# Two-layer encoder trunk on eight cores: row vectors spread by TensorE instead of broadcast loads

### What does this kernel compute?

```python
def rms_norm(x, g):
    return x * rsqrt(mean(x * x, -1) + EPS) * g
def layer_norm(x, g, b):
    xc = x - mean(x, -1)
    return xc * rsqrt(mean(xc * xc, -1) + EPS) * g + b

def gmlp_spatial_gating(z_in, ln_g, ln_b, w_s, b_s):      # layer 0's token mixer
    z = gelu(z_in)
    u, v = z[..., :768], layer_norm(z[..., 768:], ln_g, ln_b)
    # blocks of 128 tokens, 4 groups of 192 columns; w_s causal by chunks of 64
    return u * (einsum('gts,bnsgc->bntgc', w, v) + b_s.T)

def memory_cross_attention(xq, mem, ln_mem, w_mem_kv, q_norm, k_norm):   # 4 heads of 64, 256 memory tokens
    q = rms_norm(heads(xq), q_norm)
    kv = rms_norm(mem, ln_mem) @ w_mem_kv
    k = rms_norm(heads(kv[..., :256]), k_norm)
    return softmax(q @ k.T / 8) @ heads(kv[..., 256:])

def reference(x, mem, positions, ...):                     # x 512 x 1024, two layers
    for i in range(2):
        h = rms_norm(x, ln_mix[i])
        if i == 0:
            proj = h @ a_w_in                              # 1024 x 1792
            tok, xq = gmlp_spatial_gating(proj[:, :1536], ...), proj[:, 1536:]
        else:
            proj = h @ b_w_in                              # q 768, k 192, v 192, xq 256
            q, k = rope(rms_norm(q, b_q_norm), positions), rope(rms_norm(k, b_k_norm), positions)
            tok = swa_gqa_sinks(q, k, v, b_sinks)          # window of two chunks, 12 heads on 3
        cross = memory_cross_attention(xq, mem, ...)
        x = x + concat([tok, cross]) @ w_out[i]
        h = rms_norm(x, ln_mlp[i])
        x = x + square(relu(h @ w_up[i])) @ w_down[i]      # 1024 x 4096 x 1024
    return x
```

### What was edited?

The row vectors are loaded as one line on one partition. TensorE multiplies the line with a line of ones, in four places, into free banks or free columns of banks, and VectorE (the first 1,024 columns) and ScalarE (the rest) copy the result to where the broadcast load had put it. Four filler matmuls go. Of the table only the columns before the mask are loaded to all partitions, the mask to the one that reads it; of the carried block's gate weights only the 64 partitions that are read. The square of the memory tokens moves from VectorE to ScalarE, the angles of the rotary embedding from the start to layer 0's down projection, and some small steps of layer norm and head norm change places. Of the four stores at the end ScalarE issues two.

```diff
-    order += [f"XT0_{i}" for i in range(4)]
+    order += [f"XT0_{i}" for i in range(4)] + ["RB_0"]
     for i in range(2):
...
                 piece(f"P0.{k}", [k], N)
-            order += ["XA_0", "XA_1"]
+            order += ["XA_0", "XA_1", "RB_1"]
             for k in range(SMALL_FIRST, KT, 2):
...
+        line_a = kmemT[:].rearrange("p h m -> p (h m)")[0:1, :]
+        line_b = work[0:1, WORK - (N_ROWS - 2 * N):]
+        ones_line = vmem[0:1, 0, 0:P]
+        row_parts = {"RB_0": [(0, N, 0)], "RB_1": [(N, N, 0)], "MS": [(2 * N, N // 2, N // 2), (3 * N, N_ROWS - 3 * N, N // 4)],
+                     "AS0": [(2 * N + N // 2, N // 2, N // 2)]}
         sat = [0]
...
             sem(n) for n in ("tabs_in", "x_in", "xa_in", "mem_in", "rows_in", "ws_in", "pos_in", "stored"))
+        mask_in, ones_line_set, more_rows_in = sem("mask_in"), sem("ones_line_set"), sem("more_rows_in")
...
             sem(n) for n in ("xt_hi", "hid_hi_done", "mix_hi_done", "mem_hi_done", "mem_lo_done"))
-        ones_set, fold_set, mem_squared, x_squared = (
-            sem(n) for n in ("ones_set", "fold_set", "mem_squared", "x_squared"))
+        ones_set, fold_set, mem_squares, mem_squared, x_squared = (
+            sem(n) for n in ("ones_set", "fold_set", "mem_squares", "mem_squared", "x_squared"))
         mem1_scaled = sem("mem1_scaled")
...
             return bank(name)
+        def copy_rows(copy, name):
+            b = bank(name)
+            for c, n, at in row_parts[name]:
+                dst = ln_rows[:, c:c + n] if c < R_BQ else rows[:, c - R_BQ:c - R_BQ + n]
+                ins = copy(dst, b[:, at:at + n])
+            return ins
...
+        def store(eng, e, i):
+            c = slice(i * N // 2, (i + 1) * N // 2)
+            eng.dma_start(out[:, e * N + c.start:e * N + c.stop], x3[e * CHUNK:(e + 1) * CHUNK, c]).then_inc(stored, 16)
         @block.sync
...
-            sp.dma_start(tabs[:], tabs_d).then_inc(tabs_in, 16)
+            all_rows = rows_d.unsqueeze(0)
+            sp.dma_start(tabs[:, 0:T_MASK], tabs_d[:, 0:T_MASK]).then_inc(tabs_in, 16)
             sp.dma_start(x[:], x_d).then_inc(x_in, 16)
             load_single(0, w_single[0])
+            sp.dma_start(line_a, all_rows[:, 0:2 * N]).then_inc(rows_in, 16)
             for h in range(1, FIRST):
...
             sp.dma_start(pos_i[:], pos_d).then_inc(pos_in, 16)
+            sp.dma_start(line_b, all_rows[:, 2 * N:]).then_inc(more_rows_in, 16)
             for i in range(FIRST // LOAD, 5):
...
                 load(i)
-            all_rows = rows_d.unsqueeze(0).broadcast_to([P, N_ROWS])
-            sp.dma_start(ln_rows, all_rows[:, 0:R_BQ]).then_inc(rows_in, 16)
-            sp.dma_start(rows[:], all_rows[:, R_BQ:]).then_inc(rows_in, 16)
+            sp.dma_start(mask[HD:HD + 1, :], tabs_d[HD:HD + 1, T_MASK:]).then_inc(mask_in, 16)
             sp.dma_start(ws_main, v3(ws_d[:, 0:GROUPS * P], GROUPS)).then_inc(ws_in, 16)
-            sp.dma_start(ws_a, v3(ws_d[:, GROUPS * P:], GROUPS)).then_inc(ws_in, 16)
+            sp.dma_start(ws_a[0:CHUNK], v3(ws_d[0:CHUNK, GROUPS * P:], GROUPS)).then_inc(ws_in, 16)
             for i in range(10, (NP - SINGLES) // LOAD):
...
                 sp.wait_ge(out_ready, i + 1)
-                c = slice(i * N // 2, (i + 1) * N // 2)
-                for e in range(2):
-                    sp.dma_start(out[:, e * N + c.start:e * N + c.stop],
-                                 x3[e * CHUNK:(e + 1) * CHUNK, c]).then_inc(stored, 16)
+                store(sp, 0, i)
             sp.wait_ge(stored, 64)
...
             pool.memset(ones[:], 1.0).then_inc(ones_set, 1)
+            pool.memset(ones_line, 1.0).then_inc(ones_line_set, 1)
...
             pool.wait_ge(x_squared, 3)
+            pool.wait_ge(sin_arg, 1)
+            pool.wait_ge(mask_in, 16)
             link(pool.memset(qT[HD:HD + 1, 0:QT, :], 1.0))
...
             release(act.activation(v0[:, N - XW:], ready("P1"), ACT.Gelu, scale=r_bc), "P1")
+            act.activation(mem_sq, memT[:], ACT.Square).then_inc(mem_squares, 1)
             a = slice(0, CHUNK)
...
             act.wait_ge(r_ready, 2)
+            def to_sbuf(dst, src):
+                return act.activation(dst, src, ACT.Copy)
+            ready("AS0")
+            copy_rows(to_sbuf, "AS0")
             release(act.activation(v0a[a, 0:N - XW], ready("AS0")[a, 0:N - XW], ACT.Gelu, scale=r_a[a, :]), "AS0")
...
             b = wait_turn(act, "MS")
+            copy_rows(to_sbuf, "MS")
             release(act.activation(mem_ms, b[:, 0:MT], ACT.Sqrt, bias=eps, scale=1.0 / D), "MS")
-            act.wait_ge(ln_stats, 2)
-            root(ln_sd[:, 0:1], ln_mv[:, 1:2], 1.0)
-            root(ln_sd[a, 1:2], lna_mv[a, 1:2], 1.0, CHUNK)
-            act.wait_ge(sums_ready, 1)
-            root(n0_ss[:, 0:XH], n0_ss[:, 0:XH], 1.0 / HD)
             act.wait_ge(mem_r_ready, 1)
...
                 release(act.activation(vmem[:, m, :], bank(name)[:, XW:], ACT.Identity, scale=mem_r[:, m:m + 1]), name)
+            act.wait_ge(ln_stats, 2)
+            root(ln_sd[:, 0:1], ln_mv[:, 1:2], 1.0)
+            root(ln_sd[a, 1:2], lna_mv[a, 1:2], 1.0, CHUNK)
+            act.wait_ge(sums_ready, 1)
+            root(n0_ss[:, 0:XH], n0_ss[:, 0:XH], 1.0 / HD)
             splits.through("P3.0")
...
             mean_square(ms, x[:], work[:, 2 * D:3 * D])
-            splits.through("DN0_0.6")
-            act.wait_ge(sin_arg, 1)
-            act.activation(trig[:], trig[:], ACT.Sin).then_inc(trig_done, 1)
             act.wait_ge(mem_squared, 1)
...
             ins.then_inc(mem1_scaled, 1)
+            splits.through("DN0_0.12")
+            act.wait_ge(sin_arg, 1)
+            act.activation(trig[:], trig[:], ACT.Sin).then_inc(trig_done, 1)
             splits.upto(N_SPLIT)
...
                 release(act.activation(hid1[:, KT * j:KT * (j + 1), :], v3(wait_turn(act, name), KT), ACT.Square), name)
+            for i in range(2):
+                act.wait_ge(out_ready, i + 1)
+                store(act, 1, i)
...
                 splits.upto(pieces)
+                if (what, i) in (("XT0", 3), ("XA", 1)):
+                    name = "RB_0" if what == "XT0" else "RB_1"
+                    wait_turn(dve, name)
+                    release(copy_rows(dve.tensor_copy, name), name)
             splits.upto(7)
-            angles(lambda: splits.upto(splits.next + 1))
             a = slice(0, CHUNK)
...
             dve.reciprocal(r_bc, ms).then_inc(r_ready, 1)
+            splits.upto(10)
             dve.wait_ge(root_done, 2)
...
-            link(dve.tensor_tensor(mem_sq, memT[:], memT[:], ALU.mult))
             mem_lo_part(0, range(2, KT))
...
             release(dve.tensor_copy(y_a[:, N - XW:], ready("A1", True)), "A1")
+            dve.wait_ge(mem_squares, 1)
             for n in (KT // 2, KT // 4, 1):
...
-            dve_read("P0")
-            dve_read("P1")
+            wait_read(dve, "P0")
+            wait_read(dve, "P1")
             layer_norm(v0, ln_st, ln_mv, P)
-            dve_read("AS0")
-            dve_read("AS1")
+            splits.through("P2.1")
+            wait_read(dve, "AS0")
+            wait_read(dve, "AS1")
             layer_norm(v0a, lna_st, lna_mv, CHUNK)
-            dve_read("MS")
+            wait_read(dve, "MS")
             dve.reciprocal(mem_r, mem_ms).then_inc(mem_r_ready, 1)
+            splits.through("P2.2")
+            dve.wait_ge(k_scaled, MT)
+            squares(km, sq_km, n0_ss[:, XH:], MT * XH)
+            splits.through("P2.3")
             dve.wait_ge(root_done, 4)
...
             link(dve.reciprocal(ln_r[a, 1:2], ln_sd[a, 1:2]))
-            dve.wait_ge(rows_in, 32)
+            wait_read(dve, "MS")
+            wait_read(dve, "AS0")
             head_scale(xq0, n0_ss[:, 0:XH], 5, n0_r[:, 0:XH], XH).then_inc(heads_ready, 1)
-            splits.through("P2.3")
-            dve.wait_ge(k_scaled, MT)
-            squares(km, sq_km, n0_ss[:, XH:], MT * XH)
+            splits.through("P3.0")
...
+            head_scale(km, n0_ss[:, XH:], 6, n0_r[:, XH:], MT * XH).then_inc(heads_ready, 1)
             centred(v0, ln_mv, P)
-            head_scale(km, n0_ss[:, XH:], 6, n0_r[:, XH:], MT * XH).then_inc(heads_ready, 1)
             splits.through("P3.1")
...
             hid_lo_part(PANELS - 1)
+            splits.through("DN0_0.3")
+            angles(lambda: splits.upto(splits.next + 1))
             splits.through("DN0_0.8")
...
+            def rows_to_all(name):
+                o = open_turn(name)
+                for c, n, at in row_parts[name]:
+                    line = line_a[:, c:c + n] if c < 2 * N else line_b[:, c - 2 * N:c - 2 * N + n]
+                    ins = pe.matmul(o[:, at:at + n], ones_line, line, start=True, stop=True)
+                return ins
             def keep_busy(name, src, n):
...
                 transpose_x(f"XT0_{i}", x, 2 * i, 2)
-            keep_busy("A0", x[:, 0:N], 1)
+            pe.wait_ge(ones_line_set, 1)
```

(11 more changed lines are left out.)

### What did one profiled run look like?

The page is one execution under the profiler, slowest core; times in us unless marked ns, Lnnn a source line. Parts: engine busy times, 40 slices in busy tenths (PEclk is TensorE's granted clock), DMA queues, the critical chain, the costliest instruction groups (busy, mean ns, idle before and its releaser), DMA issues.

```text
span 307.1 us, 3488 instructions; the slowest of 8 cores (301.7 to 307.1 us)
## 1 busy us (share of the span) xinstructions
PE 270.8 (88%) x1273; PEld 175.8 (57%) x1273; DVE 171.9 (56%) x278; ACT 156.6 (51%) x246; POOL 1.5 (1%) x7
## 2 busy tenths in 40 slices
PE   4799999898999999999999999987999999655562
PEld 4368668566788888888888845963333333111110
DVE  0689999989799999996999215264011000000001
ACT  2599982866798888899987033483100000000000
POOL 0000000000000000010000000000000000000000
PEclk9999999999999999999999999999999999999999
DMA  7999999999989999999999999999999999999951
GB/s 130 329 332 328 339 312 347 335 343 299 333 281 284 316 348 343 340 343 344 344 323 355 340 314 343 349 330 348 340 351 330 352 342 336 308 311 299 302 218 35
DMA packets 16080, 96.66 MB, mean 315 GB/s; under 512 B 1920, under 2 KB 2432, under 8 KB 5824
## 3 DMA queue, kind: packets, MB, share of 16 engines
q1 hardware_dynamic: 16064, 96.45, 95.1%
HBM read 96.18 MB, written 0.26 MB: 314 GB/s over the span
## 4 chain that ended last, share of the span: by engine, by line
PE 52%; DMA 24%; DVE 14%; SPq 4%; issue 2%; ACT 1%; DVEq 0%; ACTq 0%
DMA w_raw<-in_W 17%; PE bank L1272 11%; PE bank L1236 11%; PE bank L1238 10%; PE bank L1237 10%; DMA w_raw_late<-in_W 7%; DVE w_lo L521 4%; PE bank L1550 3%; SPq L554 2%; PE bank L1524 2%; PE bank L1482 1%; DVE hid_lo L885 1%; DVE work L975 1%; DVE work L981 1%; DVE small L902 1%
## 5 line engine op out<-in xcount | busy, mean ns | idle before, releaser
L521 DVE TENSOR_TENSOR w_lo<-w_raw,w_hi 128x1024 fp32r<-128x1024 f32 (+1 forms) x92 | 106.0, 1195 | 5.9 <-ACT w_hi L623 5.6
L623 ACT ACTIVATE w_hi<-w_raw 128x1024 fp32r<-128x1024 f32 (+1 forms) x92 | 92.7, 1040 | 11.2 <-PE bank L1238 8.2
L1236 PE MATMUL bank<-w_hi,xg_hi 128*128 128x512 f32 (+1 forms) x96 | 38.0, 396 | 2.0 <-DVE w_lo L521 1.6
L1236 PE MATMUL bank<-w_hi,hid_hi 128*128 128x512 f32 x96 | 38.5, 401 | 0.7 <-issue 0.6
L1238 PE MATMUL bank<-w_lo,hid_hi 128*128 128x512 f32 x96 | 37.5, 390 | 0.0
L1237 PE MATMUL bank<-w_hi,hid_lo 128*128 128x512 f32 x96 | 37.5, 390 | 0.0
L1237 PE MATMUL bank<-w_hi,xg_lo 128*128 128x512 f32 (+1 forms) x96 | 36.6, 382 | 0.0
L1238 PE MATMUL bank<-w_lo,xg_hi 128*128 128x512 f32 (+1 forms) x96 | 36.6, 381 | 0.0
L1272 PE MATMUL bank<-w_raw,hid 128*64 128x512 f32 x72 | 17.4, 601 | 13.8 <-DMA w_raw<-in_W 13.8
L1201 DVE SCALAR_TENSOR_TENSOR x<-bank,small,x 128x256 f32<-128x256 f32 x2 | 0.9, 480 | 47.5 <-PE bank L1272 47.5
L1272 PE MATMUL bank<-w_raw,xg 128*64 128x512 f32 x104 | 23.4, 596 | 0.0
(11 more groups left out here) (218 smaller groups left out, 293.3 us busy)
## 6 DMA issues: line engine op xcount, KB each, us to landing
w_raw<-in_W SPq DMA_DIRECT2D x65, 1024.0 KB, 14.2
w_raw_late<-in_W SPq DMA_DIRECT2D x14, 1024.0 KB, 24.5
w_raw<-in_W SPq DMA_DIRECT2D x8, 512.0 KB, 30.7
w_raw_late<-in_W SPq DMA_DIRECT2D x6, 512.0 KB, 22.0
w_raw<-in_W SPq DMA_DIRECT2D x2, 768.0 KB, 12.4
w_raw<-in_W SPq DMA_DIRECT2D x4, 256.0 KB, 8.3
memT<-in_memT_d SPq DMA_DIRECT2D x1, 1024.0 KB, 16.2
w_raw<-in_rows_d SPq DMA_DIRECT2D x1, 768.0 KB, 27.8
```

The source lines that it names most:

```text
L521: eng.tensor_tensor(part(w_lo, h % SPLIT, name), part(w_raw, raw_slot(h), name), part(w_hi, h % SPLIT, name).bitcast(F32), ALU.subtract).t ...
L623: act.activation(part(w_hi, h % SPLIT, name), part(w_raw, raw_slot(h), name), ACT.Copy).then_inc(w_hi_done, 1)
L1236: pe.matmul(o, hi, wh, start=start, stop=False)
```

### How fast was the old version?

| what | value |
|---|---|
| time, median of 3 | 309.59 us (308.04 to 309.94) |
| the profiled execution's own time | 308.99 us |
| its span on the slowest core | 307.1 us (cores 301.7 to 307.1) |
| busy: PE, PEld, DVE, ACT | 270.8, 175.8, 171.9, 156.6 us |
| granted TensorE clock, slowest core | 1.000 |
| DMA | 96.66 MB, mean 315 GB/s; the one queue's packets fill 95.1% of 16 engines' span |
| waits of the loads for VectorE's low parts | 118.5 us in 45 waits |
| last matmuls of the program | start 300.24 us, 1.94 us |
| the four stores (SyncE) | issued from 302.73 us on, over 2.46 us; 2.1 us median to landing |

### Did it help?

New time over old: 1.0048, so close to no change.

The kernel after takes 311.6 us (median of 11, 310.39 to 313.06) against 309.94 us of the kernel before (median of 11, 308.04 to 310.51): a ratio of 1.0048, 95% interval 1.0028 to 1.0068. It is slower by half a per cent. 1.04 MB less are moved (95.62 against 96.66 MB), and less time passes between the last step and the end, yet the end comes later.

What follows compares the result with a forecast made beforehand. The end was taken as set by 96.66 MB through one nearly always full DMA queue. 309.6 - 3.2 (bytes) - 1.0 (stores), and perhaps 0.4 of the stall at 80 to 90 us, gave 305.0 us, range 302.8 to 307.8.

Steps and rivals of the forecast that it cites:

- the term for the bytes: In the DMA queue: about 1.04 MB less to load, at 326 GB/s worth 3.2 us, of which about 3 us survive.
- That ScalarE could take the square at no cost: ScalarE takes the square of memory and some short copies; the sum has no term for it.
- That TensorE's row matmuls about replace the filler matmuls removed: On TensorE: the added row matmuls take about the place of the removed fillers; no term in the sum.
- the condition: The gain before 40 us is lost in the 80 to 90 us stall unless first-layer compute moves up as far.
- The stores: At the end: the last two stores no longer queue behind others, so about 1 us comes off.
- The way to the other side: ScalarE, loaded with square and copies, delays Gelu and MS steps; ring starves 4 us more, saved bytes lost: 311 us.
- VectorE was indeed relieved: VectorE sheds the 2.21 us square and an estimated 2 us of angles, in the stretch where it is the chain.

### Why was the prediction wrong?

The forecast was 305.0 us, in a range of 302.8 to 307.8; the kernel takes 311.6 us against 309.94 before, slower by 0.48% (0.28 to 0.68%).

**The main cause** is the square of the memory tokens, moved from VectorE to ScalarE, and the clock of TensorE that falls in the wait it makes. On VectorE it ended at 34.8 us; in ScalarE's stream, behind four weight splits and a Gelu, it ends at 42.28 us. VectorE stands 3.06 us and TensorE 2.29 us for it (1.50 to 2.29 over the cores), TensorE's granted clock goes to 0.50 from about 46 to 52 us, and layer 0 is some 3.4 us late when it reaches its memory scores (69.0 against 65.6 us, medians of the cores). With the square alone put back on VectorE and all else of the change kept, the kernel takes 306.05 to 308.38 us, a ratio of 0.994 (0.989 to 0.999) to the kernel before where the whole change has 1.0048. That is about 3.3 of the 6.6 us between the forecast and the time; most of the rest is the term for the bytes, below. Fillers in TensorE's wait, with the square left on ScalarE, gave 308.22 and 308.81 us: by these times the fall of the clock is some 0.7 of what the move costs, and by the start of the memory scores (67.1 us) about half; the wait itself is the rest. In the kernel before, the same move alone brought the wait and the fall of the clock on all eight cores, but lengthened the cores' median span by only 1.75 us, and its one time, 308.99 us, does not show it. So what the move costs depends on the rest of the change; why was not tried.

**That ScalarE could take the square at no cost** was the step that failed ("ACT takes the square and some short copies", with no term in the sum). It counted what an engine has to do, not when its result is wanted. ScalarE was full from 30 to 40 us (9.97 us of 10 in both kernels), the square came last in what it had queued, and its reader is on the path.

**That TensorE's row matmuls about replace the filler matmuls removed** was not right either. The two early fillers had stood in waits, while six passes of row matmuls (1.35 us at full clock, 1.84 us as they ran) now stand between the mean squares and the next projection. And where TensorE waited 0.28 to 0.33 us ahead of them, with the square on VectorE, its clock fell on 8 of 12 cores; in the kernel before, with the same short wait and no row matmuls, it fell on none of eight. What this costs was not measured apart.

**That the saved bytes are worth 3.2 us of the queue, and about 3 us survive**, failed too: the bytes were right (1.04 MB less), their worth was not. The forecast itself had the condition: the ring of weight buffers gives the gain back unless layer 0's compute moves up as far. It moved back instead, and the DMA share (the mean busy share of the DMA engines) from 60 to 80 us fell from 0.99 to 0.62 on the slowest cores. Even with the square on VectorE the share is only 0.74 to 0.92 over the cores of two runs, since layer 0 is then on time but not ahead. With 640 KB put back into that kernel the share was 0.93 to 1.00, the cores' median span grew by some 0.35 to 0.8 us (uncertain by about 1 us) and not 2.0, and by 100 us the weights were as far as without them: 30.2 MB had been moved against 29.7. Up to that stretch compute sets the time, not the queue.

**The stores**: about 1 us was forecast and 4.9 - 3.8 = 1.1 us were found between the last step of VectorE and the end.

**The way to the other side** that the forecast named (ScalarE, loaded with the square, delays the mean squares, the ring starves and the saved bytes are lost, 311 us) is what happened, and it was given too little weight. That its price was met is in part luck: it had no term for the fall of TensorE's clock, and with that fall taken away by the fillers the kernel took about 308.5 us. VectorE was indeed relieved, and by more than forecast: from 20 to 40 us it was busy 15.2 us against 19.3 (the angles had taken about 4 us there, not 2). But it idles 1.8 us at 28.8 to 30.7 us and 3.06 us before the sums, where the square would have had room.

Not tried apart: the changed order of VectorE's steps, and the angles moved to the down projection. From 100 to 290 us, where the angles now are, the DMA share stays at 1.00 on every core, so that a delay there did not reach the queue.

### What carries over to other kernels?

Before moving work to a less busy engine, look at what that engine has queued in the stretch and at who reads the result: the place in its stream counts, not its share of the span. A kernel that is bound by its weight stream at the end may be bound by compute ahead of a full ring; bytes saved before that stretch are only worth what the compute gains as well, and the wait of the queue for free slots shows it. A wait of TensorE can cost twice, as here, where some 6 us at half clock followed 2.3 us of waiting; filler matmuls in the wait are a cheap way to see how much of a loss is clock.

### What was not expected of the hardware?

TensorE's granted clock fell to 0.50 (1.2 of 2.4 GHz) after it had idled 2.29 us and then run matmuls of one column and the first row matmuls; a matmul of 512 columns then started every 0.43 us against 0.23 us. It fell on all eight cores (waits of 1.50 to 2.29 us), and also, with no row matmuls, on all eight cores of the kernel before with the square on ScalarE (waits of 2.60 to 2.64 us). With the wait filled by 1.88 us of matmuls on 128 rows the clock stayed at 1.00 through the same row matmuls, on all eight cores. The Trainium skill, page "TensorE: Matmul & The Clock Gate", Part 1, says that the clock is gated by how busy TensorE has lately been, with a half-rate and a full-rate state; the trace agrees, with 0.50 and 1.00 in the rows and a spacing that doubles.

A short wait could be enough. In the kernels with the square on VectorE the row matmuls followed a wait of 0.28 to 0.33 us on 12 of 32 profiled cores, and the clock fell on 8 of these; on the other 20, with no wait shown, it held. In the kernel before, with waits of 0.31 to 0.33 us and no row matmuls, it held on all eight. So the row matmuls seem to have a part in it; which part was not tried.

A matmul whose operand has one row cost about as much time as one with 128: a row matmul of 512 columns, in two passes, took 1.12 us at full clock and 2.07 us in the first microseconds, a filler of 512 columns on 128 rows, also in two passes, 1.13 and 1.91 us in the same two places of the kernel before.
